# A causal attention loop with its mask moved to TensorE, one minimum and one copy per head pair, and a recurrence tail moved to GpSimd

## The chip, the cores and the metric

The kernel runs on one core of one Trainium2 chip. The metric is device time in microseconds (us) of one execution; lower is better. The engines are named as the profile names them: PE is TensorE's matmul, PEld its weight load, DVE is VectorE, ACT is ScalarE, POOL is GpSimd, SP is SyncE.

## The reference, cut to what matters

The program is two pre-norm residual layers over 512 tokens of width 1024. Each layer has a mixer (a gated linear recurrence, six heads of latent attention, six heads of sparse attention, all read from one projection and joined by one output projection) and then a feed-forward part: dense in layer 0, a mixture of eight experts in layer 1. What the change touches is the masked softmax of both attentions and the end of the recurrence:

```python
def masked_softmax(s, mask):
    s = jnp.where(mask, s, NEG_INF)
    m = jnp.max(s, axis=-1, keepdims=True)
    e = jnp.where(mask, jnp.exp(s - m), 0.0)
    return e / jnp.maximum(jnp.sum(e, axis=-1, keepdims=True), 1e-30)
...
s = jnp.einsum('bqhd,bkhd->bhqk', qi, k).astype(jnp.float32) * scale
p = masked_softmax(s, (kpos[None, :] <= qpos[:, None])[None, None])
...
out = gt[..., 0:1] * o_c + gt[..., 1:2] * o_s + gt[..., 2:3] * o_w
...
return rg_lru(xc, wa, ba, wx, bx, lam) * jax.nn.gelu(y_in)
```

With 512 tokens the selected branch (up to 16 blocks where there are 8) and the window branch (512 wide) of the sparse attention both see every earlier key, so both are plain causal attention, like the latent one.

## The kernel before, in words

All three compute engines run their queues in the order in which the program issues them; nothing is rescheduled. A list, PREPARE, orders the projections of a layer. Then comes the attention loop, written once for each engine with the same counter g.

Work of the loop: there are NU = 9 pairs of heads, u = 0 to 8. Six of them are "nsa" (three head pairs times two branches; the two heads of a pair lie on partitions 0 to 63 and 64 to 127), the last three are "mla" (96 partitions a head). Each pair has TT = 4 blocks of 128 query rows, i = 0 to 3, and block i sees (i + 1) * 128 keys. So g = 4 u + i runs over ND = 36 pair blocks, and n = 2 g + ab counts the single heads. For one g:

- PE, `scores`: two fp32 products, one a head, into one of four score banks. It waits for the exponentials of g - 2, which empties the banks.
- DVE, `maximum`: for each head one custom instruction that subtracts the scores from the mask row and reduces to the minimum of the result, so that the bank then holds the negated, masked scores and `nmx` the negated maximum. It waits for that head's product and tells ACT.
- ACT, `exps`: for each head one exponential with `nmx` as bias, bank to SBUF, with its row sum.
- DVE, `scale` and `scaled`: the reciprocal of the row sums (times the gate, through a prepared reciprocal `ginv` of the gates), then one multiplication of each head's block.
- PE, `turn`: i + 1 transposes a head into one of two banks, one bank a head.
- ACT, `turned`: one copy a head from that bank to SBUF.
- PE, `values`: the products with the values, for the pair before, key block kb = i.

The queues of one loop step g stand like this:

```
PE   scores(g); turn(g-3); values of the pair before
DVE  maximum, both heads of g; scale(g-2); scaled, both heads of g-2;
     w_remainder at g = 3; lru_finish at g = 14 to 21; collect at every fourth g
ACT  exps(g); w_hi at g = 2; gelu_tanh at g = 12 and 13; turned(g-3)
```

`turn` of head n waits for `pn` (its block scaled) and for `pt` of n - 2 (the copy that emptied the same bank one step earlier). `collect` takes a finished pair from its output bank. Twelve and thirteen steps in, ACT makes the tanh of the recurrence's gate; from g = 14 on DVE runs `lru_finish`, eight instructions, one a step, that end in the two 16-bit halves that the output projection reads (`lru_out`). On POOL's queue, ahead of all this in layer 0, stand 19 DMA issues that blank two DRAM buffers; after them POOL waits for `lru_out` and then squares the new residual. SP waits for `lru_out` after the last pair's values.

Of the kernel before, what the change touches and what calls it, by code (L numbers as in the profile page):

```python
# [29 lines left out]
P = 128  # L30
T = 512
# [37 lines left out]
NEG = -1.0e30  # L69
SCALE_MLA = float(DQK) ** -0.5  # L70
# [37 lines left out]
TANH_DUO, FINISH_DUO = 12, 14  # L108
# [37 lines left out]
def trunk(nc, io, known):  # L146
    with ExitStack() as ctx:
# [40 lines left out]
        causal = sb("causal", T)  # L188
# [25 lines left out]
        ARENA = 34176  # L214
# [28 lines left out]
        PT_ = arena[:, used[0]:used[0] + 2 * 2 * NP_ + T]  # L243
# [5 lines left out]
        wuq = room(2 * HEADS * UQ).rearrange("p (c m) -> p c m", c=2)  # L249
        qh = room(HEADS * T).rearrange("p (h t) -> p h t", h=HEADS)  # L250
# [4 lines left out]
        PROW = 5 * P  # L255

        def turned_block(s, ab, i):

            a = s * TT * PROW + (0 if ab == 0 else (TT - 1 - i) * PROW)
            if ab == 0:
                return PT_[:, a:a + TT * PROW].rearrange("p (r c) -> p r c", c=PROW)[:, 0:i + 1,
                                                                                     (i + 1) * P:(i + 2) * P]
            w = PROW + P
            return PT_[:, a:a + (i + 1) * w].rearrange("p (r c) -> p r c", c=w)[:, :, 0:P]

        def turned_row(s, ab, kb):
            a = s * TT * PROW + (kb * PROW + P + kb * P if ab == 0 else (TT - 1 - kb) * PROW)
            return PT_[:, a:a + T - kb * P]  # L270
# [104 lines left out]
        ginv = small[:, 144:144 + TT * GATES].rearrange("p (i h b) -> p i h b", i=TT, b=3)  # L375
# [5 lines left out]
        bank = [ctx.enter_context(nc.psum_tensor(f"bank{i}", [P, T], F32)) for i in range(8)]  # L381
        RING = 8
        score_bank = [bank[2], bank[3], bank[0], bank[1]]
        turn_bank = [bank[4], bank[5]]
# [700 lines left out]
        def _(pe):  # L1085
# [43 lines left out]
            for l in range(DEPTH):  # L1129
# [187 lines left out]
                def scores(g):  # L1317
# [12 lines left out]
                    for ab in range(2):  # L1330
# [8 lines left out]
                        else:  # L1339
                            q, k = qh[0:DQK, h, i * P:N], kh[0:DQK, h, 0:N]  # L1340
                        pe.matmul(score_bank[n % 4][:, 0:N], q, k, start=True,  # L1341
                                  stop=True).then_inc(*signal("s_mm", l, n))

                def turn(g):
# [3 lines left out]
                    for ab in range(2):  # L1348
# [4 lines left out]
                        if n >= 2:  # L1353
                            pe.wait_ge(*ready("pt", l, n - 2))
                        for kb in range(i + 1):
                            at = kb if ab == 0 else i - kb
                            mm = pe.transpose(turn_bank[n % 2][:, at * P:(at + 1) * P],  # L1357
                                              Pt[u % 2][:, ab, OFF[i] + kb * P:OFF[i] + (kb + 1) * P],
                                              ident[:, :])
                        mm.then_inc(*signal("pt_mm", l, n))  # L1360

                def values(u, kb):
# [15 lines left out]
                    if kb == 0:  # L1378
                        pe.wait_ge(*ready("pt", l, u * ITEMS + ITEMS - 1))
# [50 lines left out]
        def _(act):  # L1430
# [56 lines left out]
            for l in range(DEPTH):  # L1487
# [69 lines left out]
                def uq(h):  # L1557
                    act.wait_ge(*ready("uq_mm", l, h))
                    act.activation(qh[0:DQK, h, :], bank[ring_of[("uq", l, h)]][0:DQK, :], ACT.Copy,
                                   scale=SCALE_MLA).then_inc(*signal("uq", l, h))  # L1560
# [88 lines left out]
                def exps(g):  # L1649
                    u, i = divmod(g, TT)  # L1650
                    if u >= 2 and i == 0:
                        act.wait_ge(*ready("pt_mm", l, (u - 2) * ITEMS + ITEMS - 1))
# [8 lines left out]
                def turned(g):  # L1661
# [106 lines left out]
        def _(dve):  # L1768
# [107 lines left out]
            for l in range(DEPTH):  # L1876
# [19 lines left out]
                def feat_out(j):  # L1896
# [4 lines left out]
                    if (name, c) == ("qdn", 1):  # L1901
# [5 lines left out]
                                             scalar=(SCALE_NSA if name == "q" else 1.0) / (SW * SX),  # L1907
# [94 lines left out]
                def uq(h):  # L2002
# [5 lines left out]
                    link(dve.scalar_tensor_tensor(out=tmp[rows, 3, :], in0=b[turned, :], scalar=SCALE_MLA,  # L2008
# [47 lines left out]
                def cmp_probs(_):  # L2056
# [11 lines left out]
                    dve.reciprocal(ginv, gates).then_inc(*signal("ginv", l))  # L2068
# [9 lines left out]
                def lru_finish(c, step):  # L2078

                    h = tmp[:, c, :]  # L2080
                    if step == 0:
                        dve.wait_ge(*ready("gelu_y", l, c))
                        dve.wait_ge(*ready("lru_step", "scan", l, c))
                        dve.scalar_tensor_tensor(out=yl[:, c, :], in0=tmp[:, 2 + c, :], scalar=1.0, in1=yl[:, c, :],
                                                 op0=ALU.add, op1=ALU.mult).then_inc(*signal("lru_end", l, c, 0))
                    elif step == 1:
                        dve.wait_ge(*ready("lru_end", l, c, 0))
                        dve.scalar_tensor_tensor(out=h, in0=h, scalar=0.5, in1=yl[:, c, :], op0=ALU.mult,
                                                 op1=ALU.mult).then_inc(*signal("lru_end", l, c, 1))
                    elif step == 2:  # L2090
                        dve.wait_ge(*ready("lru_end", l, c, 1))
# [22 lines left out]
                def scale(g):  # L2114
# [3 lines left out]
                    if g == 0:  # L2118
                        dve.wait_ge(*ready("ginv", l))
# [518 lines left out]
```

## Time and profile before

| what | value |
|---|---|
| median of 3 timed runs | 1374.83 us (1374.44 to 1375.63) |
| span of the profiled execution, first to last instruction | 1373.5 us |
| median less span | 1.3 us |
| busy share PE, PEld, DVE, ACT, POOL | 95%, 60%, 72%, 50%, 10% |
| mean granted TensorE clock | 0.991 |
| attention loop of layer 0 / layer 1 | 144.1 to 241.9 us / 765.0 to 861.7 us |

The profile page gives the span of the profiled execution and no time of its own for it, so the span stands for it; the 1.3 us by which the median of the timed runs is longer lie around it. The two attention loops together are 194.5 us, 14% of the span; the rest is projections, the dense part and the experts, whose instructions the change does not touch.

### The profile page before, as it was taken

What the parts mean: (1) busy time and instruction counts of PE and PEld (TensorE: products, weight loads), DVE (VectorE), ACT (ScalarE), POOL (GpSimd) and SP (SyncE); (2) the same over time, 40 slices, a digit from 0 to 9 for tenths busy, and PEclk for the clock granted to TensorE, in tenths of its full rate; (3) what the DMA queues carried; (4) which work ended last, traced back from release to release, by engine and by line L of the source; (5) the groups of instructions that cost most, each with busy time, mean ns of one, the idle gap of its engine ahead of it and who ended that gap; (6) DMA issues with size and microseconds to landing.
All of it is one profiled execution on the core that took longest, in us unless ns stands there. A gap on an engine that the chain in (4) does not pass through costs nothing.

```text
span 1373.5 us, 24997 instructions
## 1 busy us (share of the span) xinstructions
PE 1309.3 (95%) x10313; PEld 817.6 (60%) x10313; DVE 993.8 (72%) x1611; ACT 686.0 (50%) x1042; POOL 131.8 (10%) x113
## 2 busy tenths in 40 slices
PE   7999899999999999999999999989999999999992
PEld 4347445444444444444356445559988988988981
DVE  6985797686650366334895797567888889989996
ACT  5244676253320232212245776347487677677672
POOL 0010420320000000031010100320400000000003
PEclk9999999999999999999999999999999999999996
DMA  8330685324320344003331100229899999999975
GB/s 308 112 104 16 231 293 173 138 98 179 138 92 0 116 160 168 0 16 134 138 93 32 31 1 1 78 80 366 331 368 386 333 349 396 369 367 383 368 296 200
DMA packets 39998, 255.69 MB, mean 186 GB/s; under 512 B 5626, under 2 KB 6650, under 8 KB 25418
## 3 DMA queue, kind: packets, MB, share of 16 engines
q1 hardware_dynamic: 30490, 220.20, 42.6%
q0 software_dynamic: 8960, 33.26, 7.3%
q8 instruction: 84, 1.38, 0.4%
q10 hardware_dynamic: 432, 0.59, 0.1%
q14 instruction: 32, 0.26, 0.1%
HBM read 218.28 MB, written 33.65 MB: 183 GB/s over the span
## 4 chain that ended last, share of the span: by engine, by line
PE 81%; DVE 8%; issue 5%; DMA 3%; ACT 2%; POOL 1%; SPq 0%; DVEq 0%; POOLq 0%; ACTq 0%
PE bank L1120 19%; PE bank L1121 19%; PE bank L1122 19%; PE bank L1341 3%; PE bank L1387 2%; PE bank L1357 2%; DVE bank L2111 2%; DVE arena L2134 2%; PE bank L681 1%; PE bank L683 1%; PE bank L682 1%; PE bank L673 1%; PE bank L672 1%; PE bank L671 1%; DMA expert_slots<-arena,row_index 1%
## 5 line engine op out<-in xcount | busy, mean ns | idle before, releaser
L931 DVE SCALAR_TENSOR_TENSOR arena<-arena 128x3072 f16<-128x3072 f32 x86 | 288.3, 3352 | 10.8 <-ACT arena L785 10.7
L785 ACT ACTIVATE arena<-arena 128x3072 f16<-128x3072 f32 x86 | 237.9, 2767 | 41.6 <-DMA arena<-in_ew 19.9
L1120 PE MATMUL bank<-arena 128*128 128x144 bf16 (+3 forms) x894 | 219.3, 264 | 6.8 <-DVE arena L931 2.9
L1121 PE MATMUL bank<-arena 128*128 128x144 f16 (+3 forms) x894 | 219.2, 264 | 0.0
L1122 PE MATMUL bank<-arena 128*128 128x144 bf16 (+3 forms) x894 | 219.2, 264 | 0.0
L1120 PE MATMUL bank<-hh,wring_hi 128*128 128x512 bf16 x352 | 133.9, 380 | 0.0
L1122 PE MATMUL bank<-hh,wring_lo 128*128 128x512 bf16 x352 | 133.7, 380 | 0.0
L1121 PE MATMUL bank<-hl,wring_hi 128*128 128x512 f16 x352 | 133.7, 380 | 0.0
L1122 PE MATMUL bank<-hh,arena 128*128 128x512 bf16 x338 | 128.1, 379 | 0.0
L1121 PE MATMUL bank<-hl,arena 128*128 128x512 f16 x338 | 128.1, 379 | 0.0
L1120 PE MATMUL bank<-hh,arena 128*128 128x512 bf16 x338 | 128.1, 379 | 0.0
L1120 PE MATMUL bank<-wring_hi,arena 128*128 128x112 bf16 (+1 forms) x704 | 113.6, 216 | 0.6 <-DVE arena L931 0.5
L1122 PE MATMUL bank<-wring_hi,arena 128*128 128x112 bf16 (+1 forms) x704 | 113.5, 216 | 0.0
L1121 PE MATMUL bank<-wring_lo,arena 128*128 128x112 f16 (+1 forms) x704 | 113.4, 216 | 0.0
L1460 ACT ACTIVATE wring_hi<-wstage 128x1024 f16<-128x1024 f32 x44 | 46.3, 1054 | 131.2 <-PE bank L1122 124.4
L1120 PEld LDWEIGHTS bank<-arena 128*128 128x128 f16 x894 | 87.4, 98 | 32.5 <-DVE arena L931 3.5
L1657 ACT ACTIVATE arena<-bank,small 128x128 f32<-128x128 f32 (+3 forms) x144 | 75.0, 525 | 57.0 <-DVE small L2111 51.8
L1121 PEld LDWEIGHTS bank<-arena 128*128 128x128 f16 x894 | 87.5, 98 | 22.8 <-issue 0.3
L1122 PEld LDWEIGHTS bank<-arena 128*128 128x128 f16 x894 | 87.5, 98 | 22.4
L2111 DVE CUSTOM_DVE_ANT_0 bank<-bank,causal 128x128 f32<-128x128 f32 (+3 forms) x144 | 68.7, 510 | 22.0 <-PE bank L1341 21.1
L1476 ACT ACTIVATE arena<-arena 128x512 f32<-128x512 f32 x22 | 13.9, 630 | 135.1 <-DVE arena L1832 135.1
L671 PE MATMUL bank<-arena 128*128 128x144 bf16 (+2 forms) x352 | 74.2, 233 | 1.6 <-DVE arena L964 1.6
(332 smaller groups left out, 2618.3 us busy)
## 6 DMA issues: line engine op xcount, KB each, us to landing
arena<-in_ew SPq DMA_DIRECT2D x86, 1536.0 KB, 9.1
arena<-in_dw SPq DMA_DIRECT2D x22, 1536.0 KB, 6.5
wstage<-in_w_chunk SPq DMA_DIRECT2D x44, 512.0 KB, 3.6
expert_results<-iota POOLq DMA_DIRECT2D x9, 2048.0 KB, 21.3
arena<-in_cmp_w SPq DMA_DIRECT2D x2, 2048.0 KB, 10.0
expert_slots<-iota POOLq DMA_DIRECT2D x5, 512.0 KB, 18.8
expert_results<-wstage SPq DMA_DIRECT2D x5, 512.0 KB
arena<-in_w_tok SPq DMA_DIRECT2D x2, 1096.0 KB, 7.3
```

The lines of the kernel that those rows point to most:

```text
L671: pe.matmul(out, hi, a_hi, start=(first and m % 2 == 0), stop=False, skip_group_check=True)
L785: act.activation(ew_hi_[:, G % EP, :], ew[:, G % ES, :], ACT.Copy, scale=SW).then_inc(M["hi_ready"], 1)
L931: dve.scalar_tensor_tensor(out=ew_lo_[:, G % EP, :], in0=ew[:, G % ES, :], scalar=SW, in1=ew_hi_[:, G % EP, :], op0=ALU.mult, op1=ALU.subt ...
L1120: pe.matmul(out, w_hi, x_hi, start=first, stop=False)
L1121: pe.matmul(out, w_hi, x_lo, start=False, stop=False)
L1122: return pe.matmul(out, w_lo, x_hi, start=False, stop=last)
L1341: pe.matmul(score_bank[n % 4][:, 0:N], q, k, start=True, stop=True).then_inc(*signal("s_mm", l, n))
L1357: mm = pe.transpose(turn_bank[n % 2][:, at * P:(at + 1) * P], Pt[u % 2][:, ab, OFF[i] + kb * P:OFF[i] + (kb + 1) * P], ident[:, :])
L1387: mm = pe.matmul(ob[ab * HD:(ab + 1) * HD, kb * P:T], v, turned_row(u % 2, ab, kb), start=(kb == 0 and kind == "mla"), stop=(closes and kb ...
L1460: act.activation(wring_hi[:, J % WR, :, :], wstage[:, J % WS, :, :], ACT.Copy, scale=SW).then_inc(*signal("w_hi", J))
L1657: act.activation(Pt[u % 2][:, ab, OFF[i]:OFF[i] + N], score_bank[n % 4][:, 0:N], ACT.Exp, bias=nmx[:, n % 8:n % 8 + 1], scale=-1.0, accum_ ...
L2111: dve.tensor_tensor_reduce(block, block, causal[:, T - (i + 1) * P:], -1.0, 3.0e38, ALU.add, ALU.min, nmx[:, m:m + 1]).then_inc(*signal("n ...
```

## The change

It does six things in each layer's loop.

1. The mask becomes part of the scores' accumulation: after the two products of a step PE adds, for each head, one bf16 product of the identity and a 128x128 mask (0 or 1e30) into the last 128 columns of the bank. The keys (or, for mla, the queries) are negated ahead, by the sign of a scale factor that was already there, so that the bank holds negated scores.
2. `maximum` is one plain minimum over both heads' banks, after both products and both mask products.
3. ACT waits once a step for that minimum, ahead of both exponentials.
4. `scale` is one reciprocal; the gate goes as a second scalar into `scaled`. `ginv` goes.
5. `turned` is one copy of both heads' banks, signalled once; `turn` waits for the copy of the step before, both heads, ahead of its first transpose. The layout of the turned blocks in SBUF changes, and the arena grows by 352 words a partition.
6. `lru_finish` goes from DVE's queue; five instructions a half (ten in all) do it on POOL's queue, ahead of the place where POOL waited for it and, in layer 0, behind the 19 blanking DMAs.

```diff
-                        pe.matmul(score_bank[n % 4][:, 0:N], q, k, start=True,
-                                  stop=True).then_inc(*signal("s_mm", l, n))
+                        pe.matmul(score_bank[n % 4][:, 0:N], q, k, start=True, stop=False)
+                    for ab in range(2):
+                        mm = pe.matmul(score_bank[(2 * g + ab) % 4][:, i * P:N], identb, causalb, start=False, stop=True)
+                    mm.then_inc(*signal("s_mm", l, g))
...
-                        if n >= 2:
-                            pe.wait_ge(*ready("pt", l, n - 2))
+                        if g >= 1 and ab == 0:
+                            pe.wait_ge(*ready("pt", l, g - 1))
                         for kb in range(i + 1):
...
-                        mm.then_inc(*signal("pt_mm", l, n))
+                    mm.then_inc(*signal("pt_mm", l, g))
...
+                    act.wait_ge(*ready("nmx", l, g))
                     for ab in range(2):
                         n, N, at = 2 * g + ab, (i + 1) * P, 2 * i + ab
-                        act.wait_ge(*ready("nmx", l, n))
...
-                    for ab in range(2):
-                        n = 2 * g + ab
-                        act.wait_ge(*ready("pt_mm", l, n))
-                        act.copy(turned_block(u % 2, ab, i),
-                                 turn_bank[n % 2][:, 0:(i + 1) * P].rearrange("p (k q) -> p k q", q=P)
-                                 ).then_inc(*signal("pt", l, n))
+                    act.wait_ge(*ready("pt_mm", l, g))
+                    act.copy(turned_block(u % 2, i),
+                             turn_pair[:, :, 0:(i + 1) * P].rearrange("p a (k q) -> p a k q", q=P)
+                             ).then_inc(*signal("pt", l, g))
...
-                    dve.reciprocal(ginv, gates).then_inc(*signal("ginv", l))
...
-                def maximum(n):
-                    i = n // 2 % TT
-                    dve.wait_ge(*ready("s_mm", l, n))
-                    m = n % 8
-                    block = score_bank[n % 4][:, 0:(i + 1) * P]
-                    dve.tensor_tensor_reduce(block, block, causal[:, T - (i + 1) * P:], -1.0, 3.0e38, ALU.add,
-                                             ALU.min, nmx[:, m:m + 1]).then_inc(*signal("nmx", l, n))
+                def maximum(g):
+                    i, m = g % TT, 2 * g % 8
+                    dve.wait_ge(*ready("s_mm", l, g))
+                    dve.tensor_reduce(nmx[:, m:m + 2], score_pair[g % 2][:, :, 0:(i + 1) * P], AX_X,
+                                      ALU.min).then_inc(*signal("nmx", l, g))
...
-                    if kind == "nsa":
-                        link(dve.scalar_tensor_tensor(out=r, in0=total, scalar=1e-30, in1=ginv[:, i, c:c + 4:3, br],
-                                                      op0=ALU.max, op1=ALU.mult))
-                    else:
-                        link(dve.tensor_scalar(r, total, 1e-30, None, ALU.max))
-                    dve.reciprocal(r, r).then_inc(*signal("scale", l, g))
+                    dve.reciprocal(rsum[:, u % 2, 2 * i:2 * i + 2],
+                                   ssum[:, u % 2, 2 * i:2 * i + 2]).then_inc(*signal("scale", l, g))
...
+                    if kind == "nsa":
+                        gate_at = 2 * P + 3 * head_of(u, at % 2) + br
+                        ins = dve.tensor_scalar(v, v, rsum[:, u % 2, at:at + 1], vtok[:, i, gate_at:gate_at + 1],
+                                                ALU.mult, ALU.mult)
...
-                    if 0 <= g - FINISH_DUO < 4 * LC:
-                        lru_finish(*divmod(g - FINISH_DUO, 4))
...
-                pool.wait_ge(*ready("lru_out", l, LC - 1))
+                for c in range(LC):
+
+                    h, y, u = tmp[:, c, :], yl[:, c, :], tmp[:, 2 + c, :]
+                    pool.wait_ge(*ready("gelu_y", l, c))
+                    pool.tensor_scalar(u, u, 1.0, 0.5 * SX, ALU.add, ALU.mult).then_inc(*signal("lru_end", l, c, 0))
...
+                    pool.tensor_tensor(y, u, y, ALU.mult).then_inc(*signal("lru_end", l, c, 1))
...
+                    pool.tensor_tensor(h, h, y, ALU.mult).then_inc(*signal("lru_end", l, c, 2))
...
+                    pool.tensor_copy(mixh[:, c, :], h).then_inc(*signal("lru_end", l, c, 3))
...
+                    pool.tensor_tensor(mixl[:, c, :], h, mixh[:, c, :], ALU.subtract).then_inc(*signal("lru_out", l, c))
```

## Rows read from the trace of the kernel before

**Rows 1.** The chain that ended last, share of the span by engine

```profile
PE 81%; DVE 8%; issue 5%; DMA 3%; ACT 2%; POOL 1%; SPq 0%; DVEq 0%; POOLq 0%; ACTq 0%
```

**Rows 2.** Windows: both attention loops; stretch, length, busy by engine, granted clock, DMA

```profile
144.10:241.90 97.80, 88.84 (x494) 44.17 (x494) 81.24 (x308) 66.50 (x219) 21.45 (x23) 1.00 0.73 242
765.00:861.70 96.70, 88.59 (x494) 44.37 (x494) 79.56 (x309) 66.64 (x220) 3.80 (x4) 1.00 0.03 9
```

**Rows 3.** Timeline, PE, layer 0: scores of four row blocks 3, last values; start, duration

```profile
158.17 1.13 PE L1341 MATMUL bank<-arena 64*128 64x512 f32 x4
...
198.29 1.13 PE L1341 MATMUL bank<-arena 64*128 64x512 f32 x4
...
209.46 1.99 PE L1341 MATMUL bank<-arena 96*128 96x512 f32 x4
...
230.42 1.99 PE L1341 MATMUL bank<-arena 96*128 96x512 f32 x4
...
239.49 2.38 PE L1387 MATMUL bank<-arena 128*64 128x512 f32 x16 [0.45 <-ACT arena L1668]
```

**Rows 4.** Timeline, PE: one nsa pair, transposes, scores, transposes, scores, transposes

```profile
162.71 0.66 PE L1357 MATMUL bank<-ident,arena 128*128 128x128 f32 x4
...
164.09 0.70 PE L1341 MATMUL bank<-arena 64*128 64x256 f32 x4
...
166.96 1.09 PE L1357 MATMUL bank<-ident,arena 128*128 128x128 f32 x8
...
168.35 1.13 PE L1341 MATMUL bank<-arena 64*128 64x512 f32 x4
...
172.05 0.63 PE L1357 MATMUL bank<-ident,arena 128*128 128x128 f32 x4 [0.26 <-ACT arena L1668]
```

**Rows 5.** Timeline, all engines: one mla pair, from transposes to the next pair's transposes

```profile
213.36 0.63 PE L1357 MATMUL bank<-ident,arena 128*128 128x128 f32 x4
...
219.75 1.99 PE L1341 MATMUL bank<-arena 96*128 96x512 f32 x4
...
221.77 0.70 DVE L2111 CUSTOM_DVE_ANT_0 bank<-bank,causal 128x512 f32<-128x512 f32 x1
...
222.56 0.69 ACT L1657 ACTIVATE arena<-bank,small 128x512 f32<-128x512 f32 x1
...
223.24 0.42 ACT L1668 COPY arena<-bank 128x128 f32<-128x128 f32 x2
...
223.64 0.63 PE L1357 MATMUL bank<-ident,arena 128*128 128x128 f32 x4
```

**Rows 6.** Groups by form, whole span: plain reductions (DVE) and bank copies (ACT)

```profile
L2060 DVE TENSOR_REDUCE small<-arena 128x24 f32<-128x744 f32 x2 | 1.9, 929 | 0.8 <-ACT arena L1598 0.8
...
L2264 DVE TENSOR_REDUCE arena<-arena 128x32 f32<-128x256 f32 x2 | 0.8, 420 | 0.1
...
L1668 ACT COPY arena<-bank 128x512 f32<-128x512 f32 x36 | 19.3, 592 | 1.3 <-PE bank L1357 1.3
...
L1668 ACT COPY arena<-bank 128x128 f32<-128x128 f32 x36 | 7.7, 273 | 0.0
```

**Rows 7.** Groups by form, whole span: the exponentials on ACT

```profile
L1657 ACT ACTIVATE arena<-bank,small 128x512 f32<-128x512 f32 x36 | 24.6, 686 | 9.0 <-DVE small L2111 8.3
...
L1657 ACT ACTIVATE arena<-bank,small 128x128 f32<-128x128 f32 x36 | 12.9, 364 | 25.4 <-DVE small L2111 20.9 <-PE bank L1357 4.5
```

**Rows 8.** Timeline, PE, experts: two successive 16-bit products of 168 columns

```profile
1101.12 0.24 PE L1121 MATMUL bank<-arena 128*128 128x168 f16 x1
1101.19 0.24 PE L1122 MATMUL bank<-arena 128*128 128x168 bf16 x1
```

**Rows 9.** Timeline: DVE scaling a pair block beside POOL work and without; POOL product

```profile
143.71 1.27 POOL L2374 TENSOR_TENSOR arena<-arena 128x512 f32<-128x512 f32 x1
...
153.88 1.34 DVE L2134 TENSOR_SCALAR arena<-arena,small 128x384 f32<-128x384 f32 x2
...
163.67 0.75 DVE L2134 TENSOR_SCALAR arena<-arena,small 128x384 f32<-128x384 f32 x2
```

More of the change, by code:

```diff
@@ L69 @@
 NEG = -1.0e30
+MASKED = 1.0e30
 SCALE_MLA = float(DQK) ** -0.5
@@ L105 @@
 GELU_ROOT = 0.7978845608028654
-TANH_DUO, FINISH_DUO = 12, 14
+TANH_DUO = 12
 WS, WR = 2, 3
@@ L186, in trunk @@
         ones = sb("ones", P)
-        causal = sb("causal", T)
+        causal = sb("causal", P)
+        causalb = sb("causalb", P // 2)[:, :].bitcast(BF16)
         cmask = sb("cmask", TT * NCMP)[:, :].rearrange("p (i n) -> p i n", i=TT)
@@ L211, in trunk @@
                               for v in (wring_hi_, wring_lo_))
-        ARENA = 34176
+        ARENA = 34528
         arena = sb("arena", ARENA)
@@ L242, in trunk @@
         wukv = room(2 * HEADS * HD).rearrange("p (v m) -> p v m", v=2)
-        PT_ = arena[:, used[0]:used[0] + 2 * 2 * NP_ + T]
+        PB = 3 * (TT - 1) + TT
+        PT_at = used[0]
+        PT_ = arena[:, PT_at:PT_at + 2 * 2 * PB * P].rearrange("p (s a b c) -> p s a b c", s=2, a=2, c=P)
         cw1_ = room(2 * LP * P)
@@ L374, in trunk @@
         lc = small[:, 80:100]
-        ginv = small[:, 144:144 + TT * GATES].rearrange("p (i h b) -> p i h b", i=TT, b=3)
         rmx = small[:, 100:104]
@@ L378, in trunk @@
         cmax = small[:, 108:109]
-        bank = [ctx.enter_context(nc.psum_tensor(f"bank{i}", [P, T], F32)) for i in range(8)]
+        banks = ctx.enter_context(nc.psum_tensor("bank", [P, 8 * T], F32))[:, :].rearrange("p (b t) -> p b t", b=8)
+        bank = [banks[:, i, :] for i in range(8)]
         RING = 8
         score_bank = [bank[2], bank[3], bank[0], bank[1]]
-        turn_bank = [bank[4], bank[5]]
+        score_pair = [banks[:, 2:4, :], banks[:, 0:2, :]]
+        turn_bank, turn_pair = [bank[4], bank[5]], banks[:, 4:6, :]
         out_bank = [bank[6], bank[7]]
@@ L1559, in uq @@
                     act.activation(qh[0:DQK, h, :], bank[ring_of[("uq", l, h)]][0:DQK, :], ACT.Copy,
-                                   scale=SCALE_MLA).then_inc(*signal("uq", l, h))
+                                   scale=-SCALE_MLA).then_inc(*signal("uq", l, h))
                 def uk(j):
@@ L1906, in feat_out @@
                     dve.scalar_tensor_tensor(out=home[name](c)[p0:p0 + rows, :], in0=b[p0:p0 + rows, :],
-                                             scalar=(SCALE_NSA if name == "q" else 1.0) / (SW * SX),
+                                             scalar={"q": SCALE_NSA, "ks": -1.0, "kw": -1.0}.get(name, 1.0) / (SW * SX),
                                              in1=mix_rstd[p0:p0 + rows, :], op0=ALU.mult,
@@ L2007, in uq @@
                     link(dve.tensor_tensor(a, qh[rows, h, :], cos32[rows, :], ALU.mult))
-                    link(dve.scalar_tensor_tensor(out=tmp[rows, 3, :], in0=b[turned, :], scalar=SCALE_MLA,
+                    link(dve.scalar_tensor_tensor(out=tmp[rows, 3, :], in0=b[turned, :], scalar=-SCALE_MLA,
                                                   in1=sin32[turned, :], op0=ALU.mult, op1=ALU.mult))
@@ L2076, in lru_scan @@
                                                ALU.add).then_inc(*signal("lru_step", "scan", l, c))
[L2078 to L2091, printed above, removed]
-                        dve.tensor_scalar(mixh[:, c, :], h, SX, None, ALU.mult).then_inc(*signal("lru_end", l, c, 2))
-                    else:
-                        dve.wait_ge(*ready("lru_end", l, c, 2))
-                        dve.scalar_tensor_tensor(out=mixl[:, c, :], in0=h, scalar=SX, in1=mixh[:, c, :], op0=ALU.mult,
-                                                 op1=ALU.subtract).then_inc(*signal("lru_out", l, c))
                 part = {"feat": feat, "rms": mix_factor, "lam": decay_rate, "wtok": wtok_lower, "norm": latent, "conv": conv, "rope": rope_step,
@@ L2144, in _ @@
                     if g < ND:
-                        maximum(2 * g)
-                        maximum(2 * g + 1)
+                        maximum(g)
                     if g >= 2:
@@ L2517, in tables @@
     t["byrank"] = np.tile(np.r_[NE - 1 - e, e, CAPS, RANK_AT].astype(np.float32), (P, 1))
-    t["causal"] = np.zeros((P, T), np.float32)
-    t["causal"][:, T - P:] = np.where(r[None, :] <= r[:, None], 0.0, NEG)
+    t["causal"] = np.where(r[None, :] <= r[:, None], 0.0, MASKED).astype(np.float32)
     end = np.arange(NCMP) * CMP_STRIDE + CMP_LEN - 1
```

36 lines of the change are left out of this document (16 added, 20 removed).

## Prediction

> **What bounds the kernel now.** I read four views, from coarse to fine. The chain of the whole run says that PE carries most of it [rows 1], and the change touches only the two attention loops, so the second view is the two windows that hold them: PE is busy 88.84 of 97.80 us in layer 0 and 88.59 of 96.70 us in layer 1, DVE 81.24 and 79.56, ACT 66.50 and 66.64, at full clock [rows 2]. The reader is to see two things. DVE is loaded, but PE is the fullest, and it stands idle for only 8.96 + 8.11 = 17.1 us in both loops together; that is the most that any relief of DVE or ACT can give back. The third view is PE's timeline, cut at the scores of row block 3, once per pair: four pairs take 198.29 - 158.17 = 40.12 us, the next 11.17, the next two 20.96, and from the last such scores to the last values it is 9.07 [rows 3]. The fourth view is one pair on all engines [rows 5], because with a PE this full the question is not how much work the others have but how late they answer.
>
> I write S, M, E, C, T, V for scores, minimum, exponentials, copy (`turned`), transposes and values, with the row block as number. Queue order gives a loop: PE runs S(g), T(g-3), V; ACT runs E(g), C(g-3). T(g-3) overwrites the bank that C(g-4) empties, and C(g-4) stands on ACT behind E(g-1), which needs M(g-1), which needs S(g-1). So T waits for S, M, E and C of one step earlier, while PE has only T, V and S of one step to fill the time. Row block 3 shows it. S3 ends at 219.75 + 1.99 = 221.74; the second head's M starts at 221.77, its E at 222.56, the first C at 223.24, and T1 starts at 223.64 [rows 5]: 1.90 us, just when PE is done with T0, V0 and S0. In the nsa pairs T1 already waits a little for ACT [rows 4]. Before, this chain is short because M and E of the first head run while PE still computes the second, and T needs only the first head's copy.
>
> **The change, part by part.** *Minimum, wait and copy per pair.* The saving in work is small, the chain gets longer, since nothing of one head overlaps the other any more. A plain reduction takes 420 ns for 256 columns and 929 ns for 744 [rows 6], 1.043 ns a column; both heads of row blocks 0 to 3 have 256, 512, 768, 1024 columns: M = 0.42, 0.69, 0.95, 1.22 us. (The rows read SBUF, the new one reads banks; the old custom minimum read 512 columns from a bank in 0.70 us [rows 5], as this line gives, so I keep it.) E is two instructions of 0.364 to 0.686 us [rows 7], in steps of 0.107: 0.73, 0.94, 1.16, 1.37 together. One copy goes from 273 ns for 128 columns to 592 for 512 [rows 6], so both heads in one take 0.38, 0.59, 0.80, 1.02. The hand-overs are 0.03 from S to M, 0.09 from M to E and 0.13 from copy to T (223.24 + 0.27 to 223.64) [rows 5]: 0.25. From the end of S to the T that waits:
>
> after S3 (C0, T1): 1.22 + 1.37 + 0.38 + 0.25 = 3.22 us, where it was 1.90;
> after S2 (C3, T0): 0.95 + 1.16 + 1.02 + 0.25 = 3.38;
> after S1 (C2, T3): 0.69 + 0.94 + 0.80 + 0.25 = 2.68.
>
> *Masks on PE.* Two more products a step, 36 steps a layer, directly in the chain. Two 16-bit products of 168 columns start 0.07 us apart and last 0.24 [rows 8]; at 128 columns the pair costs 0.10 us if both stream, 0.31 if the second's whole duration shows. I take 0.15, nearer to the streaming row, since PE's queue is full around them.
>
> *An mla pair.* T1 starts 1.99 + 0.15 + 3.22 = 5.36 us after S3 does. From T1 to the next S3 PE runs without a stop, 219.75 - 213.36 = 6.39 [rows 5], plus two masks, 0.30. Period 12.05; before, 223.64 - 213.36 = 10.28.
>
> *An nsa pair.* S3 is shorter: 1.13 + 0.15 + 3.22 = 4.50. From T1 to S3, 168.35 - 162.71 = 5.64, plus 0.30. On the way T3 must wait: S1 starts 1.38 after T1, so T3 may start at 1.38 + 0.70 + 0.15 + 2.68 = 4.91 after T1, and PE is there at 4.25 + 0.30 = 4.55 [rows 4]: 0.36. Period 10.80. In every other pair the values of the compressed branch stand between S3 and T1; PE itself needs 162.71 - 158.17 = 4.54 there [rows 3, 4], with a mask 4.69, and the period is 10.99. Four pairs: 2 x 10.80 + 2 x 10.99 = 43.6, before 40.12: +3.5.
>
> *The rest of a layer.* The 11.17 us pair holds such values too and gains only three masks: +0.45. Two mla periods: 24.1 for 20.96: +3.1. In the tail each step waits for the copy before: T1 at 5.36, then T1 0.63, C1 0.59, T2 0.85 (between its neighbours), C2 0.80, T3 1.09, C3 1.02 and six hand-overs of 0.09 (mean of 0.13 and about 0.05): 10.9 for 9.07, +1.8. The first 14 us of the loop are set by the same chain and by two weight conversions; a longer E against a shorter M and `scale` come out at about 0, with 1 us either way.
>
> *DVE relieved.* The eight `lru_finish` steps, one small instruction per `scale` and `ginv` leave DVE. What they delayed is inside the old intervals above, which the new ones replace; nothing more is earned. `ginv` lay in front of a wait for PE. The second scalar in `scaled` I cost at nothing: T1 needs it 3.22 us after S3's end, DVE is done after about 1.22 + 0.2 + 0.75 = 2.2. If that cover were gone, a tenth more on each scaling would be 0.05 us a step, 4 us in all.
>
> *The finish on POOL.* Ten instructions a layer; the products take 1.27 us [rows 9], the others I take at that too, so about 13 us a layer, 26 if each took twice as long. In layer 1 they start when ACT has made the tanh, at steps 12 and 13 of 36, a third into a loop of 97 us, and end long before it does; in layer 0 it stands behind POOL's 19 DMA issues, whose busy time is in the 21.45 us of that loop [rows 2], and still ends before the last values. Behind it wait POOL's squares of the new residual, which need the output projection first, and SP, which waits for the last values anyway. Cost 0 for the work. Its side effect is on DVE: beside POOL work a scaled pair took 1.34 us, without 0.75 [rows 9]. At most 20 instructions x 0.59 = 12 us; the cover is the 1.0 us by which scaling is ahead of T1 above, so I take 0. The Trainium skill (SBUF — State Buffer, Who interferes with whom) says why the two rows differ: VectorE's fast scaling and any GpSimd instruction share one pair of ports, held for a whole instruction. By that rule a hit costs up to one POOL product, 1.27 us, and only the 0.3 us that the cover doesn't hold would reach PE, some 5 us in all; by the row it is 0. I keep the row.
>
> **Sum.** A layer: 3.5 + 0.45 + 3.1 + 1.8 = 8.9 us; two layers 17.7. The profiled span goes from 1373.5 to 1391.2; the median of the runs shown lies 1.3 above the span, so 1392.5, and I say 1392 us. Masks at 0.10, no wait at T3, hand-overs 0.1 shorter and a good start of the loop bring the same case to about 1385; masks at 0.25 and half of POOL's 5 us to 1400.
>
> **Rivals.** *PE's idle time is given back (faster).* If the new chain fits under PE's own work, T no longer waits and what DVE caused is gone: -17.1 us of idle time, +72 x 0.15 = 10.8 for the masks, 1368.5 us. For it speaks DVE's 83% [rows 2]. It decides where the chain after S3 is shorter than PE's 1.90 us of cover; I count 3.22 with no part removable. The Trainium skill (Perfetto Trace Analysis, Optimizing Scalar/DVE Operations) has the rule behind this rival: fewer, larger operations help throughput if the engine is saturated. The windows show it busy for 83%, not saturated, so I don't follow the rule.
>
> *Masks alone.* The chain is covered, but PE gains nothing and pays for the masks: 1374.8 + 10.8 = 1385.6. It needs the same cover as the first rival.
>
> *They cancel.* The chain costs half of what I count and the idle time comes back: about 1375.
>
> *POOL blocks DVE.* Hits of 0.59 us on all 20 reach PE: 1392 + 12 = 1404. Against it: 1 us of cover in each step.
>
> **How the numbers follow.** My case 0.66; faster 0.14; masks alone 0.10; cancelling 0.06; POOL 0.04. Within 0.2% (2.7 us) of before is about what a measurement of this kernel can tell from no change: slower 0.66 + 0.10 + 0.04 = 0.80, same 0.06, faster 0.14. The range runs from 1375 (the cancelling case taken in, the faster one left out) to 1401; my case alone has 1385 to 1400.
>
> **What the profile of the changed kernel would show.** Intervals of 10.8 to 11.0 us between the scores of row block 3 in nsa pairs and 12.0 in mla pairs; T1 waiting for the copy on ACT by about 1.2 us in each mla pair; a minimum of 1.2 us at row block 3; DVE less busy in a longer loop; PE idle longer although it does more. I am wrong if T starts within 2 us of the end of S3, if a minimum over both banks takes much less than 1.2 us, or if the time falls although PE's idle time does not.

## The result and the profile after

| | before | after |
|---|---|---|
| median of the timed runs | 1374.63 us | 1396.89 us |
| span of the profiled execution | 1373.5 us | 1392.5 us (time 1394.51) |
| busy PE, DVE, ACT, POOL | 95%, 72%, 50%, 10% | 95%, 70%, 49%, 11% |
| mean granted TensorE clock | 0.991 | 0.987 |

The ratio is 1.0155 with a 95% interval of 1.0138 to 1.0171: slower, by 1.4 to 1.7%. (Of four runs of the kernel after, one of 2746.79 us is left out of the median and the ratio; the others took 1394.51, 1396.89 and 1397.91.) The forecast was 1392 us, 1375 to 1401.

The chain of the whole run looks as before, against [rows 1]:

```profile
PE 82%; issue 5%; DVE 5%; ACT 3%; DMA 3%; POOL 1%; SPq 0%; DVEq 0%; POOLq 0%; ACTq 0%
```

The windows of both attention loops, first scores to the end of the last values (stretch, length, busy by engine, granted clock, DMA), against [rows 2]:

```profile
141.54:250.28 108.74, 97.42 (x566) 49.84 (x566) 70.66 (x156) 64.04 (x183) 31.00 (x33) 0.97 0.65 216
773.41:881.07 107.66, 95.72 (x566) 48.69 (x566) 70.14 (x156) 64.09 (x184) 13.32 (x14) 0.98 0.02 7
```

Each loop is 11.0 us longer (108.74 - 97.80; 107.66 - 96.70), 21.9 us together: all but 0.4 of the 22.3 us between the medians. DVE is relieved as the change says, from 81.24 to 70.66 us, and ACT a little. PE is busy for 8.6 and 7.1 us more, part of it at a lower clock (0.97 and 0.98), and yet stands idle for 11.32 + 11.94 = 23.3 us where it was 17.1. The relief bought nothing.

PE's timeline, layer 0: the scores of row block 3 and the last values, against [rows 3]:

```profile
156.86 1.13 PE L1338 MATMUL bank<-arena 64*128 64x512 f32 x4
...
168.08 1.13 PE L1338 MATMUL bank<-arena 64*128 64x512 f32 x4
...
179.35 1.13 PE L1338 MATMUL bank<-arena 64*128 64x512 f32 x4
...
190.11 1.13 PE L1338 MATMUL bank<-arena 64*128 64x512 f32 x4
...
212.28 1.99 PE L1338 MATMUL bank<-arena 96*128 96x512 f32 x4
```

The next in the same view stand at 224.15 and 236.03, the last values at 247.90. So the mla period is 11.87 us, and the nsa pairs take 11.22, 11.27, 10.76 and, to 200.87, 10.76.

One mla pair on all engines, against [rows 5]:

```profile
212.28 1.99 PE L1338 MATMUL bank<-arena 96*128 96x512 f32 x4
...
214.10 0.28 PE L1340 MATMUL bank<-causalb,identb 128*128 128x128 bf16 x2
...
214.41 1.23 DVE L2084 TENSOR_REDUCE small<-bank 128x2 f32<-128x1024 f32 x1 [1.35 <-PE bank L1340]
...
215.67 0.69 ACT L1655 ACTIVATE arena<-bank,small 128x512 f32<-128x512 f32 x1 [1.41 <-DVE small L2084]
...
216.35 0.68 ACT L1655 ACTIVATE arena<-bank,small 128x512 f32<-128x512 f32 x1
...
217.01 0.37 ACT L1664 COPY arena<-bank 128x256 f32<-128x256 f32 x1
...
217.53 0.63 PE L1355 MATMUL bank<-ident,arena 128*128 128x128 f32 x4 [0.95 <-ACT arena L1664]
```

This is the chain in a row, nothing beside it: scores, masks, minimum, exponentials, copy, and PE's transposes, which waited 0.95 us for the copy. DVE itself waited 1.35 us for the masks, ACT 1.41 us for the minimum: every engine waits for the one before it.

The groups by form show what the single terms cost, against [rows 6, 7] (busy, mean ns of one, idle before and its releaser):

```profile
L1355 PE MATMUL bank<-ident,arena 128*128 128x128 f32 x360 | 55.1, 285 | 21.6 <-ACT arena L1664 20.8 <-DVE arena L2103 0.5
...
L2084 DVE TENSOR_REDUCE small<-bank 128x2 f32<-128x1024 f32 x18 | 22.0, 1224 | 21.7 <-PE bank L1340 21.7
...
L1664 ACT COPY arena<-bank 128x1024 f32<-128x1024 f32 x18 | 18.2, 1011 | 3.1 <-PE bank L1355 3.1
...
L2084 DVE TENSOR_REDUCE small<-bank 128x2 f32<-128x256 f32 x18 | 7.6, 421 | 5.9 <-PE bank L1340 5.8
```

The transposes now wait 20.8 us for the copy on ACT, nearly all their 21.6 us of idle time. In the kernel before the same group reads:

```profile
L1357 PE MATMUL bank<-ident,arena 128*128 128x128 f32 x360 | 55.3, 280 | 16.2 <-ACT arena L1668 8.9 <-DVE arena L2134 6.7
```

So they waited 16.2 us already, 8.9 for the copy and 6.7 for DVE's scaling. The change took the wait for the scaling away (0.5 is left) and made the wait for the copy 11.9 us longer.

### The profile page after: what moved, and what is told of

Its sections match the earlier page's. It is cut to its first block, busy times and chain, and to the rows that moved or that the text cites. A ratio compares the mean times of both kernels' runs of the same rounds, so it can differ in the third digit from the quotient of the medians.

```text
span 1392.5 us, 24791 instructions
## 1 busy us (share of the span) xinstructions
PE 1322.3 (95%) x10397; PEld 827.9 (59%) x10457; DVE 972.9 (70%) x1305; ACT 680.5 (49%) x970; POOL 151.9 (11%) x134
## 3 DMA queue, kind: packets, MB, share of 16 engines
q8 instruction: 85, 1.39, 0.4%
## 4 chain that ended last, share of the span: by engine, by line
PE 82%; issue 5%; DVE 5%; ACT 3%; DMA 3%; POOL 1%; SPq 0%; DVEq 0%; POOLq 0%; ACTq 0%
PE bank L1117 19%; PE bank L1118 19%; PE bank L1119 18%; PE bank L1338 4%; PE bank L1355 3%; PE bank L1385 2%; ACT arena L1655 2%; DVE small L2084 2%; PE bank L678 1%; PE bank L680 1%; PE bank L679 1%; PE bank L668 1%; PE bank L670 1%; PE bank L669 1%; DMA expert_slots<-arena,row_index 1%
## 5 line engine op out<-in xcount | busy, mean ns | idle before, releaser
L782 ACT ACTIVATE arena<-arena 128x3072 f16<-128x3072 f32 x86 | 237.9, 2767 | 42.2 <-DMA arena<-in_ew 23.3
L1117 PE MATMUL bank<-arena 128*128 128x144 bf16 (+3 forms) x893 | 218.9, 264 | 5.7 <-DVE arena L928 3.0
L1119 PE MATMUL bank<-arena 128*128 128x144 bf16 (+3 forms) x883 | 215.0, 262 | 0.0
L1119 PE MATMUL bank<-hh,wring_lo 128*128 128x512 bf16 (+1 forms) x344 | 130.4, 379 | 0.0
L1117 PE MATMUL bank<-hh,arena 128*128 128x512 bf16 x337 | 127.7, 379 | 1.0
L1117 PE MATMUL bank<-hh,wring_hi 128*128 128x512 bf16 (+1 forms) x332 | 126.1, 380 | 0.6 <-DVE wring_lo L1792 0.3
L1119 PE MATMUL bank<-hh,arena 128*128 128x512 bf16 x319 | 120.9, 379 | 0.0
L2084 DVE TENSOR_REDUCE small<-bank 128x2 f32<-128x256 f32 (+1 forms) x72 | 59.3, 823 | 62.4 <-PE bank L1340 62.3
L1474 ACT ACTIVATE arena<-arena 128x512 f32<-128x512 f32 x22 | 13.9, 630 | 135.1 <-DVE arena L1828 135.1
```

Source lines behind the costliest of these rows:

```text
L782: act.activation(ew_hi_[:, G % EP, :], ew[:, G % ES, :], ACT.Copy, scale=SW).then_inc(M["hi_ready"], 1)
L1117: pe.matmul(out, w_hi, x_hi, start=first, stop=False)
L1119: return pe.matmul(out, w_lo, x_hi, start=False, stop=last)
L2084: dve.tensor_reduce(nmx[:, m:m + 2], score_pair[g % 2][:, :, 0:(i + 1) * P], AX_X, ALU.min).then_inc(*signal("nmx", l, g))
```

## The experiments

Each edit is made to the kernel after unless it says otherwise. The kernel before was timed beside each group of runs (1375.0, 1375.62 and 1375.98 us). Behind each median stands the ratio to the kernel before, with its 95% interval; where medians and ratios give a difference of two runs unlike values, both are given. "Row block 3" stands for the start of its scores.

**One part undone at a time.** *Minimum, wait, transposes' signal and copy per head again*:

```diff
-                        mm = pe.matmul(score_bank[(2 * g + ab) % 4][:, i * P:N], identb, causalb, start=False, stop=True)
-                    mm.then_inc(*signal("s_mm", l, g))
+                        pe.matmul(score_bank[(2 * g + ab) % 4][:, i * P:N], identb, causalb, start=False,
+                                  stop=True).then_inc(*signal("s_mm", l, 2 * g + ab))
...
-                        maximum(g)
+                        maximum(2 * g)
+                        maximum(2 * g + 1)
...
-                    act.copy(turned_block(u % 2, i),
-                             turn_pair[:, :, 0:(i + 1) * P].rearrange("p a (k q) -> p a k q", q=P)
-                             ).then_inc(*signal("pt", l, g))
+                        act.copy(turned_block(u % 2, i)[:, ab],
+                                 turn_bank[n % 2][:, 0:(i + 1) * P].rearrange("p (k q) -> p k q", q=P)
+                                 ).then_inc(*signal("pt", l, n))
```

> The changed kernel with minimum, wait, transposes' signal and copy done head by head again; masks on TensorE, the gate in the scaling and the finish on GpSimd stay. Chain theory: the loss comes from doing both heads in one step, so T1 follows the end of S3 within about 2.0 us again and only the masks' 8 to 11 us less some idle time remain: 1374.6 + 4 to 8 = 1379 to 1383 us. Rival (masks, the switch of data type on TensorE, or GpSimd's work are the loss): no change from 1394 to 1398 us.

Measured: 1382.13 us (1380.11 to 1387.47), 1.006 [1.0043, 1.0076]. Of the loss 14.8 us go; masks, gate scalar and POOL stay, 7.1 us over before.

*The minimum and its wait alone per head*:

> The changed kernel with only the minimum and the wait of the exponentials done head by head again; the copy stays one for both heads. Chain theory: after S3 the second head's minimum 0.69, its exponential 0.69, the pair's copy 0.38 and 0.25 of hand-overs are left, 2.0 us in place of 3.2, after S2 2.4 in place of 3.4: most of the loss goes, 1380 to 1385 us. If the copy per pair is the loss: 1394 us or more.

Measured: 1386.43 us (1384.24 to 1388.88), 1.0072 [1.0045, 1.0099]: 10.5 us of the loss, 1.4 above the expected range. *The copy alone per head*:

> The changed kernel with only the copy and the transposes' wait done head by head again; the minimum stays one for both heads. Chain theory: the chain keeps 1.22 + 1.37 after S3 and loses only the second head's share of the copy, 0.1 (row block 0) to 0.45 us (row block 3) a step: 1388 to 1394 us. If the copy per pair is the loss: 1383 us or less.

Measured: 1396.2 us (1395.16 to 1397.19), 1.0149 [1.0123, 1.0175], above its range too. By the medians the copy per head earns 0.7 us while the minimum is late, and 4.3 with the minimum per head (1386.43 - 1382.13; 1.7 by the ratios). The traces do not bear out that difference: from the second to the last row block 3 of layer 1 it earns 0.9 us alone (79.31 to 78.41) and 0.8 with the minimum per head (75.70 to 74.94). In layer 0 the run with only the minimum per head has one interval of 14.19 us, in which two scaled pairs beside POOL's instructions took 2.59 and 1.59 us. So the late minimum is the greater part of the loss and the copy's length a small one.

**The chain cut, no work changed.** ACT does the old copy ahead of the new exponentials:

```diff
                 for g in range(ND + 3):
+                    if g >= 3:
+                        turned(g - 3)
                     if g < ND:
                         exps(g)
...
-                    if g >= 3:
-                        turned(g - 3)
```

> The changed kernel with one thing turned round on ScalarE's queue: the copy of step g-3 ahead of the exponentials of step g. No work is taken away or added. Chain theory: the copy no longer stands behind minimum and exponentials, the loop S, M, E, C, T is cut, and TensorE pays for its masks and little else: 1374 to 1384 us. Rival (the loss is work on TensorE or blocked VectorE): 1394 us or more, since the same work is done.

Measured: 1376.18 us (1373.38 to 1378.62), 1.0007 [0.9994, 1.002]. Every instruction of the change is still there, with the same operands; only ACT's order differs, and 20.7 us of the loss are gone. The transposes' group in that run:

```profile
L1355 PE MATMUL bank<-ident,arena 128*128 128x128 f32 x360 | 54.3, 279 | 6.4 <-DVE arena L2106 3.5 <-DVE arena L2103 1.9 <-ACT arena L1664 1.0
```

The 20.8 us of waiting for the copy are 1.0. The windows of both loops, columns as above:

```profile
142.62:239.93 97.31, 93.17 (x566) 47.46 (x566) 73.05 (x156) 64.05 (x183) 31.15 (x33) 1.00 0.73 242
764.66:862.18 97.52, 93.57 (x566) 47.58 (x566) 70.46 (x156) 64.06 (x184) 13.36 (x14) 1.00 0.02 8
```

PE stands idle for 4.14 + 3.95 = 8.1 us, where it was 23.3 in the kernel after and 17.1 before. Its busy time, 186.7 us, is 9.3 above that of the kernel before. The second mla period is 10.58 us where it was 11.87:

```profile
216.86 1.99 PE L1338 MATMUL bank<-arena 96*128 96x512 f32 x4
...
227.44 1.99 PE L1338 MATMUL bank<-arena 96*128 96x512 f32 x4
```

*The same swap in the kernel before* asks whether the order was a loss there too:

> The kernel before with only ScalarE's queue turned round: the copies of step g-3 ahead of the exponentials of step g. Chain theory: the loop through the copy bound here too, but T1 waited only 0 to 0.5 us, and the 17.1 us of idle time on TensorE hold the ramps and tails as well: 1366 to 1372 us. If the loop did not bind before: 1374 us or more.

Measured: 1368.85 us (1368.49 to 1371.87), 0.9952 [0.9938, 0.9966]. This version beats both kernels, by 6.8 and by 28.0 us. So 6.8 of the 20.7 us that the swap gives lay in the old order already; the 13.9 that remain are near the 14.8 of the run with everything per head. *The swap with the minimum per head*:

> The kernel with ScalarE's queue turned round, and with the minimum per head again (copy still per pair). If the minimum of a pair costs only through the copy that stands behind the exponentials, it costs nothing here and the time stays at 1374 to 1378. If it is late for something else too (the scaling two steps on), 1369 to 1373. If the fewer instructions on VectorE are what counts now, 1379 to 1383.

Measured: 1376.56 us (1374.09 to 1381.87), 1.0013 [0.9996, 1.003], against 1376.18; from the second to the last row block 3 the two runs take 71.45 and 71.48 us in layer 0, 72.13 and 71.93 in layer 1. So, within the 2 us that the intervals leave open, the minimum over a pair is neither gain nor loss in itself; it costs only through the copy behind the exponentials.

**The finish on POOL.** *Back on DVE in the kernel after* (`lru_finish` as before, POOL's ten instructions gone):

> The changed kernel with the recurrence's finish back on VectorE, at the steps of before. If the finish on GpSimd costs what its rows suggest (scaled pairs of 1.3 to 2.2 us beside it where others take 0.75 to 0.9, behind a chain that hides about 1 us of it): 1393 to 1396 us, 1 to 4 below the changed kernel. If the move was a relief of VectorE that the changed kernel needs: 1399 us or more.

Measured: 1396.9 us (1396.04 to 1403.18), 1.0152 [1.0136, 1.0168]: no difference from 1396.89 within the interval, some 2 us either way, so neither theory's number. The traces agree: from the second to the last row block 3 it is 79.38 us (layer 0) and 79.21 (layer 1), with the finish on POOL 79.17 and 79.31. The move neither costs nor gives anything behind the long chain. *The move alone, in the kernel before*:

> The kernel before with only the finish moved to GpSimd. Chain theory: the move isn't the loss; what eight VectorE steps a layer delayed goes, what the shared ports delay comes: 1372 to 1377 us. Rival (GpSimd is the loss): 1380 us or more.

Measured: 1379.22 us (1377.04 to 1384.24), 1.0023 [1.0013, 1.0033]. That lies between the two ranges, so the expectation missed: by itself the move costs some 3 us. The timeline of that run, all engines, shows where:

```profile
208.60 1.09 POOL L2378 TENSOR_TENSOR hl<-arena,hh 128x512 f16<-128x512 f32 x1
208.78 1.76 DVE L2114 TENSOR_SCALAR arena<-arena,small 128x256 f32<-128x256 f32 x2
209.77 0.62 POOL L2370 TENSOR_SCALAR arena<-arena 128x512 f32<-128x512 f32 x1
...
209.89 0.44 PE L1357 MATMUL bank<-ident,arena 128*128 128x128 f32 x2 [0.49 <-DVE arena L2114]
...
210.47 1.27 POOL L2372 TENSOR_TENSOR arena<-arena 128x512 f32<-128x512 f32 x1
...
210.59 0.44 PE L1357 MATMUL bank<-ident,arena 128*128 128x128 f32 x2 [0.26 <-DVE arena L2114]
...
210.91 0.86 DVE L2106 TENSOR_SCALAR small<-small 128x2 f32<-128x2 f32 x1
...
211.82 1.27 POOL L2374 TENSOR_TENSOR arena<-arena 128x512 f32<-128x512 f32 x1
212.00 1.99 DVE L2114 TENSOR_SCALAR arena<-arena,small 128x384 f32<-128x384 f32 x2
```

A scaled pair of 384 columns takes 1.99 us where it takes 0.75 without POOL work [rows 9], even a two-column instruction 0.86 us where it takes 0.16, and PE waits for DVE: it starts the transposes of the two heads at 209.89 and 210.59, each 0.20 us after a POOL instruction has ended (208.60 + 1.09, 209.77 + 0.62). The Trainium skill (SBUF — State Buffer, Who interferes with whom) gives the reason, a port pair that VectorE and GpSimd share and that one of them holds for a whole instruction; these rows agree. *Both, the swap and the finish on DVE*:

> The changed kernel with ScalarE's queue turned round and the finish back on VectorE. With the chain cut the pairs run at TensorE's pace and have less to hide behind; the profile of the run with the queue turned round has one mla interval of 12.2 us where the next has 10.6, beside GpSimd's ten instructions. If the shared ports cause that: 1371 to 1375 us, 2 to 4 below that run's 1376.2. If VectorE becomes late instead: 1377 us or more.

Measured: 1374.53 us (1369.26 to 1377.52), 0.9982 [0.9967, 0.9996]. Against 1376.18 the finish on POOL costs 1.7 us in the short chain by the medians, 3.4 by the ratios to before. The traces say 3.1: from the first row block 3 to the last values 91.08 and 91.29 us become 89.73 and 89.50. The mla interval beside which POOL worked is 10.58 us again, where the swap with POOL had 12.24.

**The masks.** *Both mask products of each step doubled* (so the mask is 2e30):

```diff
+                    for ab in range(2):
+                        pe.matmul(score_bank[(2 * g + ab) % 4][:, i * P:N], identb, causalb, start=False, stop=False)
```

> The kernel after with each step's two mask products issued twice (the first pair's flag kept open), so that the mask is 2e30 where it was 1e30. If mask products lie in the loop that sets the pace, which the 0.11 us by which the profile's steps grew suggests, 72 more pairs at 0.11 us cost 7.9 us: 1404 to 1406. If they lie beside the waits of TensorE for the copy (1 us in each latent-attention pair), much of it goes: 1397 to 1400.

Measured: 1401.18 us (1400.94 to 1405.95), 1.021 [1.0186, 1.0234]: between the two ranges, 4.3 us above the kernel after by the medians, 7.6 by the ratios to before. The mla period grows from 11.87 to 12.21 us, an nsa pair without other disturbance from 10.76 to 10.98: of the 4 x 0.11 us that a pair's doubled masks take on PE, 0.34 and 0.22 show. From the second to the last row block 3, 28 of a layer's 36 steps, it is 2.1 us in layer 0 and 1.9 in layer 1. *Doubled, with the swap*:

> The same doubling in the kernel with ScalarE's queue turned round (copy ahead of the exponentials), where TensorE waits little. If TensorE is the bound there, the whole 72 x 0.11 = 7.9 us shows over the 1376.2 of that kernel: 1383 to 1385. If something else sets the pace there, 1376 to 1380.

Measured: 1383.66 us (1383.0 to 1386.02), 1.0076 [1.0057, 1.0095]: 7.5 us more than the swap alone (9.5 by the ratios), as expected if TensorE is the bound. The mla period is 10.98 for 10.58, 0.10 a step.

**The clock.** *Eight idle products in place of two ahead of the second transposes of each loop*:

```diff
-                        spare(pe, 2, out_bank[0], identb, still)
+                        spare(pe, 8 if g == 1 else 2, out_bank[0], identb, still)
```

> The kernel after with six more idle products on TensorE (0.22 us each, 1.3 us together) ahead of the second transposes of each loop, where it stands still for 1.50 us before its granted clock falls. If the fall follows from that wait, the windows 150 to 157 and 782 to 788 us show a clock of 1.00, the second scores take 0.70 us in place of 1.23, and each layer gains about 1.5 us: 1393 to 1395. If the clock falls for another reason, or the products only delay the transposes, 1396 to 1399.

Measured: 1396.3 us (1395.34 to 1397.01), 1.0165 [1.0148, 1.0182]. The total lies in the second theory's range; in the two places themselves the clock does what the first one says. The windows of the kernel after (columns as above, the granted clock third from the end):

```profile
150.00:152.00 2.00, 1.58 (x8) 0.99 (x8) 1.95 (x5) 1.26 (x7) 2.00 (x3) 0.67 0.99 319
152.00:157.00 5.00, 5.00 (x30) 3.11 (x30) 3.07 (x8) 2.46 (x7) 1.89 (x2) 0.79 1.00 302
236.00:242.00 6.00, 4.27 (x20) 1.85 (x20) 4.16 (x11) 3.78 (x11) 0.00 (x0) 1.00 0.00 1
242.00:247.00 5.00, 5.00 (x26) 2.96 (x24) 1.25 (x4) 1.60 (x3) 0.00 (x0) 0.66 0.02 3
782.00:788.00 6.00, 5.72 (x29) 3.39 (x30) 3.74 (x10) 3.25 (x11) 0.00 (x0) 0.72 0.28 87
```

and of the run with more idle products:

```profile
150.00:152.00 2.00, 1.79 (x10) 0.86 (x9) 2.00 (x4) 1.50 (x5) 2.00 (x3) 1.00 1.01 317
152.00:157.00 5.00, 4.89 (x35) 2.85 (x35) 4.77 (x12) 3.38 (x11) 3.27 (x3) 1.00 1.02 294
236.00:242.00 6.00, 4.27 (x21) 1.72 (x20) 4.16 (x11) 3.84 (x10) 0.00 (x0) 1.00 0.00 1
242.00:247.00 5.00, 4.10 (x30) 2.32 (x29) 2.23 (x7) 2.22 (x3) 0.00 (x0) 1.00 0.00 0
782.00:788.00 6.00, 5.96 (x40) 3.13 (x37) 4.27 (x10) 4.56 (x15) 0.00 (x0) 1.00 0.27 87
```

In the first, second and last windows the clock stays at 1.00, and from one row block 3 to the next it takes 10.20 us in place of 11.47 (layer 0, 146.62 to 156.82) and 10.12 in place of 11.39 (layer 1). But the total shows no such gain within its interval: in the profiled run the clock fell elsewhere, in the tail of layer 1 (window 868 to 876), and the part after the loops was 1.5 us longer. Nor do two places in one profile show that the wait causes the fall: with the masks doubled the clock stayed at 1.00 in layer 0 behind a wait of 1.40 us, without more idle products.

## Why the prediction came out as it did

**The mechanism held.** The chain of scores, minimum, exponentials and copy sets the pace. Undoing the per-pair steps takes 15 us of the loss away, and breaking the chain at one link, ACT's order, takes 21 us away with all the work still there. PE idles longer though it does more, as the last part of the prediction says.

**The terms.** M at row blocks 0 and 3 was 0.42 and 1.22 by the plain reduction's line, and the trace has 0.421 and 1.224: the rate from SBUF holds for banks. The copy of both heads at row block 3 was 1.02, and is 1.011. From S3's start to T1 the sum said 5.36; the pair shows 217.53 - 212.28 = 5.25. The mla period was 12.05, and is 11.87: the masks show 0.10 to 0.11 where 0.15 was taken, nearer still to the streaming row. T1 waits 0.95 us in that pair, where about 1.2 was foreseen.

**Four nsa pairs** were +3.5 and came to 44.01 - 40.12 = +3.9 (layer 1 +4.2). Two of them are 10.76, below the sum. The first is 11.22, 0.2 above its 10.99, and no run isolates why. The second is 11.27, and there the prediction left something out: ACT's two tanh instructions stand in the chain, between exponentials and copy. The timeline of PE and ACT in that pair:

```profile
176.08 0.47 ACT L1655 ACTIVATE arena<-bank,small 128x256 f32<-128x256 f32 x1
...
176.53 0.63 ACT L1591 ACTIVATE arena<-arena 128x512 f32<-128x512 f32 x1
177.05 0.80 ACT L1664 COPY arena<-bank 128x768 f32<-128x768 f32 x1
177.99 1.06 PE L1355 MATMUL bank<-ident,arena 128*128 128x128 f32 x8 [0.83 <-ACT arena L1664]
```

T3 waits 0.83 us here; 21.5 us later, without the tanh, it waits 0.31, near the 0.36 of the sum. In layer 1 the same pair takes 11.28.

**The rest of a layer.** Two mla periods: +3.1 predicted, 23.75 - 20.96 = +2.8 measured. The transition: +0.45 predicted, +0.2 and +0.1 measured. The tail: +1.8 predicted; +1.65 in layer 1, +2.8 in layer 0, where part of it ran at a clock of 0.66; T1 waits 1.70 us in both. The ramp is the term that was mis-sized: "about 0, with 1 us either way" came to +1.3 and +2.3, and in both layers the clock fell there (0.67 to 0.79). With idle products that kept it at 1.00 the stretch from row block 3 to row block 3 was 1.27 us shorter in each layer, so the clock accounts for all of layer 0's excess and over half of layer 1's. What is left comes from the kernel before: at 1.00 the ramp, from the first scores to the second row block 3, takes 14.04 us in layer 0 (142.78 to 156.82) and 13.97 in layer 1, but before it took 14.06 and 12.96. In before's layer 0 PE waited there for scalings for 1.21 and 1.05 us, in layer 1 for 0.92 and 0.44, and in layer 0 POOL's DMA issues ran beside them (the 1.34 us of [rows 9]); that these are the reason is argued, not shown. If they are, a ramp undisturbed by clock and POOL costs about 1.0 us more, where nothing was taken. A layer came to 11.0 us for the 8.9 of the sum; the difference of 4.2 us in two layers is the clock in the ramps (2 x 1.27), the tanh (2 x 0.5) and layer 0's tail (1.0), and layer 1's other 1.0 us of ramp, less what the other terms came out below the sum. The profiled span grew less, by 19.0, because layer 0 reached the loop 2.57 us earlier (141.54 for 144.11): in part because before's clock was 0.57 in the window 122 to 126, ahead of the loop, and after's 1.00. PE's work in that window is projections, which the change does not touch. That the span, 1392.5, came within 1.3 us of the 1391.2 of the sum is luck: the loops cost 4.2 us more than foreseen and the rest was 2.9 shorter. The 1.3 us from span to median were taken across runs; the time of the profiled run after lies 2.0 above its own span.

**DVE relieved**: the prediction gave it nothing, and the finish put back on DVE gave 1396.9 for 1396.89. **The second scalar** was costed at nothing. It isn't free in itself, a scaled pair of 384 columns takes 0.87 us in nsa pairs against 0.75 in mla pairs, but T waits for the copy, not for the scaling (0.5 of 21.6 us). **The finish on POOL** was costed at 0 by the 1 us of cover, with 5 us by the rule of shared ports that it cites. In the kernel after, 0 is right; where the chain is short the cover is gone, and it costs 1.7 to 3.4 us (with the swap) and about 3 (alone in the kernel before). So the term was right for the reason given, the cover. The price of a hit was not: the 1.34 us of [rows 9] were taken beside POOL's DMA issues (148.03 to 156.20), not beside a product. Beside the finish's instructions a scaled pair of 384 columns took 1.70 us for 0.87 (kernel after, at 206.61) and 1.99 for 0.75 (above), 0.8 to 1.2 us more and not 0.59; the 1.27 that it worked out from that rule was nearer.

**The rivals.** That the idle time is given back was to need a chain shorter than PE's cover. The swap makes it so, and half of the 17.1 us is given back (8.1 are left), but PE's busy time grows by 9.3 us, and the change comes out at 1376 and not at 1368.5. With the same swap in the kernel before, 1368.85, the change with the finish on DVE (1374.53) costs 5.7 us by the medians and 4.1 by the ratios, less than the 7.5 at which the doubling prices the masks; whether the relief of DVE and ACT gives back the difference no run isolates. POOL blocking DVE for 12 us did not happen.

## What to carry to other kernels

Merging two small operations into one takes away their overlap across engines: in a loop whose engines answer each other, add up the chain from one engine's output to its next input, and set that against the work that the bound engine has meanwhile, before counting saved instructions. Where an old item and a new one stand in one queue, and someone waits for the old one, issue the old one first: that swap was worth 21 us in one kernel and 7 in the other, more than any instruction saved here. Work moved to GpSimd was free only where whatever waits for VectorE's scalings had slack for what a GpSimd instruction delays them, here 0.8 to 1.2 us a pair.

## What was not expected of the hardware

TensorE's granted clock falls to its lower level (1.2 of 2.4 GHz) for a few microseconds inside the loop, and products take nearly twice as long: the scores of row block 1 at 783.30 took 1.23 us, in the run with more idle products 0.70. Each fall in the loops of the kernel after came after a stretch in which PE waited, 1.50 us in both ramps and 1.70 in the layer 0 tail. But such a wait does not always do it. The layer 1 tail of the same execution has the same wait of 1.70 us and no fall. The run with doubled masks waited 1.40 us at the ramp's place in layer 0 and kept 1.00, and 1.39 in layer 1 and fell. And the run with more idle products had the same wait and the same 4.27 us of busy PE in 236 to 242 as the kernel after, and no fall behind it. Nor does a fall need a wait: ahead of before's at 122 us PE was busy without a stop. The tail of layer 1 after, and the two windows of before:

```profile
868.00:879.00 11.00, 8.04 (x46) 3.97 (x46) 6.39 (x16) 6.21 (x14) 0.00 (x0) 1.00 0.00 0
...
115.00:122.00 7.00, 7.00 (x87) 6.56 (x85) 1.65 (x7) 2.97 (x4) 0.00 (x0) 1.00 0.00 0
122.00:126.00 4.00, 4.00 (x21) 2.74 (x22) 2.14 (x4) 1.14 (x2) 0.00 (x0) 0.57 0.00 0
```

Where the falls land differs from kernel to kernel, and no run here tells what decides it; so a difference of 1 to 2 us in a stretch should be read beside its granted clock before it is explained.

A two-column instruction on VectorE took 0.86 us beside GpSimd work, 0.16 or 0.17 without: it ended at 211.77, the GpSimd instruction beside it at 211.74, so what it paid there is the rest of that instruction, whatever its own length. The minimum over both banks did not slow down: in the kernel after it took 0.96 us for 768 columns beside a POOL product, and 0.957 on the mean.
